# A two-block transformer kernel: the chain behind the last gathered row, the halves of the expert slabs and the last scaling rearranged

## The diff under test

There are four parts.

- Slot 255 is added by VectorE (`add_row`) in place of TensorE. The total, its transposes and the residual are handed on in halves of 512 features.
- The gate slab `S_G2` is stored with its two halves of columns apart and loaded in two transfers. The first waits for the arrival of the last gathered row and not for its dot product.
- Of the expert slabs only the last of each quad is loaded in halves; before it was every slab in buffer 2 or 6. The loop of loads is written out for 24 slabs and not for 8.
- At the end VectorE multiplies the two low halves with the norm's gain before the inverse is known; then ScalarE scales the low halves while VectorE makes the high ones. The queue of SyncE stores the low halves, that of ScalarE the high ones. The division by D moves into the squares.

```diff
def is_added(s):
 
-    return s // TOPK % RH > 0 and s % TOPK in ADDED
+    return s // TOPK % RH > 0 and s % TOPK in ADDED or s == SLOTS_P - 1
 
 
 def added_before(s):
...
g2_diag = [sc0[:, :], peek[:, :]]
         squared = [at(hT, i * 512, 512) for i in range(2 * NT)]
         square_sum = wr[:, 0:2 * NT]
+        low_row = [xT[:, t * 512:(t + 1) * 512] for t in range(NT)]
         M0 = 18688
         nr = NG + NE
         lg = at(big, M0, NT * nr).rearrange("p (t n) -> p t n", t=NT)
...
low, high = slice(0, SLAB // 2), slice(SLAB // 2, SLAB)
 
-            def expert_load(s, n):
+            def expert_load(s, n, halves=False):
 
                 if s == MOE_SLOTS:
                     sp.dma_start(ninth[:, :], w_stream[n]).then_inc(ninth_loaded, 16)
                     return
                 dst = slab[(S_MOE + s) % SLOTS] if s < SLOTS else extra[s - SLOTS]
                 loaded = slab_loaded[(S_MOE + s) % SLOTS] if s < SLOTS else extra_loaded[s - SLOTS]
-                if s in SPLIT:
+                if halves:
                     sp.dma_start(dst[:, low], w_stream[n][:, low]).then_inc(loaded, 16)
                     sp.dma_start(dst[:, high], w_stream[n][:, high]).then_inc(high_loaded[SPLIT.index(s)], 16)
                 else:
                     sp.dma_start(dst[:, 0:SLAB], w_stream[n]).then_inc(loaded, 16)
 
-            sp.wait_ge(dot_ready, SLOTS_P)
+            sp.wait_ge(rows_loaded[(SLOTS_P - 1) % ROWS_IN], 16 * ((SLOTS_P - 1) // ROWS_IN + 1))
             sp.wait_ge(slot_summed, summed_before(SLOTS_P - 3))
-            sp.dma_start(extra[0], w_stream[S_G2]).then_inc(g2_loaded, 16)
+            sp.wait_ge(dot_ready, SLOTS_P - 3)
+            for half in range(2):
+                c = slice(half * SLAB // 2, (half + 1) * SLAB // 2)
+                if half:
+                    sp.wait_ge(dot_ready, SLOTS_P)
+                sp.dma_start(extra[0][:, c], w_stream[S_G2][:, c]).then_inc(g2_loaded[half], 16)
             for n in range(S_OUT2, S_MOE + 2):
                 load(n, n % SLOTS, n - SLOTS + 1)
             sp.wait_ge(bank_filled, UNITS_B1 + UNITS_B2)
...
def expert_rest(r):
 
+                def ends_quad(j):
+                    return j % Q_SLABS == Q_SLABS - 1
+
                 for s in range(MOE_SLOTS):
                     sp.wait_ge(slab_used, r * MOE_SLABS + (S_MOE + s + 1))
-                    expert_load(s, S_MOE + MOE_SLOTS + 1 + s)
-                turns = (MOE_SLABS - FIRST_TURN) // MOE_SLOTS
+                    expert_load(s, S_MOE + MOE_SLOTS + 1 + s, ends_quad(MOE_SLOTS + 1 + s))
+                turns = (MOE_SLABS - FIRST_TURN) // (2 * Q_SLABS)
                 with sp.Fori(0, turns) as i:
-                    for s in range(MOE_SLOTS):
-                        n = i * MOE_SLOTS + (S_MOE + FIRST_TURN + s)
+                    for m in range(2 * Q_SLABS):
+                        n = i * (2 * Q_SLABS) + (S_MOE + FIRST_TURN + m)
                         sp.wait_ge(slab_used, n - MOE_SLOTS + 1 + r * MOE_SLABS)
-                        expert_load(s, n)
-                for n in range(S_MOE + FIRST_TURN + turns * MOE_SLOTS, S_MOE + MOE_SLABS):
-                    sp.wait_ge(slab_used, r * MOE_SLABS + (n - MOE_SLOTS + 1))
-                    expert_load((n - S_MOE - 1) % MOE_SLOTS, n)
+                        expert_load(m % MOE_SLOTS, n, ends_quad(FIRST_TURN + m))
+                for j in range(FIRST_TURN + turns * 2 * Q_SLABS, MOE_SLABS):
+                    sp.wait_ge(slab_used, r * MOE_SLABS + (S_MOE + j - MOE_SLOTS + 1))
+                    expert_load((j - 1) % MOE_SLOTS, S_MOE + j, ends_quad(j))
 
             expert_rest(0)
 
...
sp.wait_ge(slab_used, r * MOE_SLABS + (S_MOE + MOE_SLOTS + 1 - MOE_SLABS))
                     expert_load(MOE_SLOTS, S_MOE + MOE_SLOTS)
                     expert_rest(r)
+
+            for t in range(NT):
+                c = slice(t * D, t * D + 512)
+                sp.wait_ge(low_done, t + 1)
+                sp.dma_start(out[:, c], yfin[:, c]).then_inc(out_stored, 16)
 
 
         @block.gpsimd
...
act.wait_ge(idx_ready, RH + 4)
                     early_out(qT2[0][:, j * T:(j + 1) * T], n=T)
 
-            act.wait_ge(total_turned, 2)
+            act.wait_ge(total_turned, 2 * NT)
             for dst, src in ((bias2, rpb), (wf, w_four), (wr, w_router)):
                 act.dma_start(dst, src).then_inc(small2_loaded, 16)
             norm_root(6, P)
...
for i in range(2 * NT):
                 half, t = i // NT, i % NT
                 act.wait_ge(bank_summed, n_rounds * (4 * QUADS) + (1 + i))
-                nc.scalar.activation(squared[i], bank(4 + 2 * t + half), ACT.Square,
+                nc.scalar.activation(squared[i], bank(4 + 2 * t + half), ACT.Square, scale=D ** -0.5,
                                      accum_out=square_sum[:, i:i + 1]).then_inc(final_squared, 1)
             act.wait_ge(final_inv, 1)
             nc.scalar.activation(final2, final2, ACT.Sqrt).then_inc(final_root, 1)
-            for q in range(OUT_PARTS):
-                act.wait_ge(final_done, q + 1)
-                c = slice(q * 512, (q + 1) * 512)
+            act.wait_ge(final_root, 1)
+            act.wait_ge(low_weighted, NT)
+            for t in range(NT):
+                c = slice(t * D, t * D + 512)
+                nc.scalar.activation(yfin[:, c], low_row[t], ACT.Copy, scale=final2[:, t:t + 1]).then_inc(low_done, 1)
+            for t in range(NT):
+                act.wait_ge(final_done, t + 1)
+                c = slice(t * D + 512, (t + 1) * D)
                 act.dma_start(out[:, c], yfin[:, c]).then_inc(out_stored, 16)
-            act.wait_ge(out_stored, 16 * OUT_PARTS)
+            act.wait_ge(out_stored, 32 * NT)
 
 
         @block.tensor
...
def turn_total(t):
 
-                pe.wait_ge(tile_total, t + 1)
-                for c in range(KD):
-                    ins = nc.tensor.transpose(bank(4 + 2 * t + c // 4, P, c % 4 * P), acc[:, c * P:(c + 1) * P], ident)
-                ins.then_inc(total_turned, 1)
-
+                for half in range(2):
+                    pe.wait_ge(tile_total, 2 * t + half + 1)
+                    for c in range(4 * half, 4 * half + 4):
+                        ins = nc.tensor.transpose(bank(4 + 2 * t + half, P, c % 4 * P), acc[:, c * P:(c + 1) * P], ident)
+                    ins.then_inc(total_turned, 1)
+
+            last_summed = (PICKS - 1, SLOTS_P - 2)
             for s in range(SLOTS_P):
                 t = s // PICKS
                 if not is_added(s):
...
for half in range(2):
                         mm(bank(4 + 2 * t + half), diag[i % DIAGS],
                            uv[s % ROWS_IN][:, D + half * 512:D + (half + 1) * 512], start=s % PICKS == 0,
-                           stop=s % PICKS == PICKS - 1, skip_group_check=True, signal=slot_summed if half else None)
+                           stop=s in last_summed, skip_group_check=True, signal=slot_summed if half else None)
                 if s == query_at(1, 0):
                     pe.wait_ge(norm_done, 4 * KD)
                 for m in range(RH):
...
early_fill([(i * P, P, feature_tile(k_view(S_Q2), j + i, 0)) for i in range(2)])
 
             turn_total(1)
-            pe.wait_ge(g2_loaded, 16)
-            g2 = extra[0].rearrange("p (k n) -> p k n", k=KD)
+            g2 = extra[0].rearrange("p (h k n) -> p h k n", h=2, k=KD)
+
+            def gate_tile(j, t):
+                return feature_tile(g2[:, j // 2], j % 2, t)
+
             u = unit[0]
             unit[0] += 1
             for j in range(4):
-                chain(bank(unit_bank(u), P, j * P), feature_tile(g2, j, 0), bank_filled if j == 3 else None)
+                pe.wait_ge(g2_loaded[j // 2], 16)
+                chain(bank(unit_bank(u), P, j * P), gate_tile(j, 0), bank_filled if j == 3 else None)
                 if j == 1:
                     norm(6, P)
             pe.wait_ge(early_stored, early[0])
...
chain(bank(0, T, j * T), [(const("dch_c"), tCS[:, j * T:(j + 1) * T]),
                                           (const("dch_s"), tCS[:, 512 + j * T:512 + (j + 1) * T])],
                       four_filled if j else None)
-            fill([(j * P, P, feature_tile(g2, j, 1)) for j in range(2)])
+            fill([(j * P, P, gate_tile(j, 1)) for j in range(2)])
             pe.wait_ge(four_stored, 3)
             pe.wait_ge(shift_summed, 1)
             mm(bank(0, nr), ones, shift_sum, start=True, stop=True, signal=shift_filled)
...
pe.wait_ge(shift_ready, 1)
 
             def last_projection():
-                fill([(j * P, P, feature_tile(g2, 2 + j, 1)) for j in range(2)])
+                fill([(j * P, P, gate_tile(2 + j, 1)) for j in range(2)])
 
             attention(1, last_projection)
             pe.wait_ge(head_stored, 2 * UNITS)
...
def expert_high(i, h, r):
 
-                if h is None and i == MOE_SLOTS:
-                    return
                 s, n, before = expert_slot(i, h, r)
-                if s in SPLIT:
```

(46 more changed lines are left out.)

## The program it belongs to

```python
def _peer(...):                       # block one, per block of 128 tokens
    ...
    act = jax.nn.gelu(jnp.einsum('mhkd,md->mhk', expert_u[idx], xb))
    w = (g * act).astype(xb.dtype)
    return jnp.einsum('mhk,mhkd->md', w, expert_v[idx])

x = x + g2 * _peer(...)
...
ux = (rms_norm(x, norm1) * (1 + sc1) + sh1) @ w_in      # block two
...
conv_x = bx * short_conv(cx * hx, w_conv)
x = x + g1 * mix_out(fx, attn_x, conv_x, w_fourier, w_out)
hx2 = rms_norm(x, norm2) * (1 + sc2) + sh2
for e in range(32):
    he = jax.nn.silu(t @ w_gate[e]) * (t @ w_up[e])
    y = y + combine[:, e:e + 1] * (he @ w_down[e])
x = x + g2 * y
return rms_norm(x, norm_final)
```

## The kernel as it stood

| | before |
|---|---|
| time, median of 3 runs | 1662.59 us |
| time of the profiled execution | 1665.38 us |
| span of its profile | 1663.6 us |
| TensorE busy | 1356.7 us (82%) |
| VectorE busy | 779.5 us (47%) |
| ScalarE busy | 452.1 us (27%) |
| GpSimd busy | 312.6 us (19%) |
| moved by DMA | 583.53 MB, mean 351 GB/s |

### Profiler output for the unedited kernel

The page is one execution under the profiler, slowest core; times in us unless marked ns, Lnnn a source line. Parts: engine busy times, 40 slices in busy tenths (PEclk is TensorE's granted clock), DMA queues, the critical chain, the costliest instruction groups (busy, mean ns, idle before and its releaser), DMA issues.

```text
span 1663.6 us, 19162 instructions
## 1 busy us (share of the span) xinstructions
PE 1356.7 (82%) x7116; PEld 780.4 (47%) x7116; DVE 779.5 (47%) x1887; ACT 452.1 (27%) x1233; POOL 312.6 (19%) x272
## 2 busy tenths in 40 slices
PE   5999999999878988779798876799996765676666
PEld 3467886697435554335354542386841221221222
DVE  2102774428787776788878886527320010010001
ACT  2111214312353443455543443215110000000000
POOL 0000000003344434454454444102000000000000
PEclk8999999999999999799999999899997797888798
DMA  9557336937999999999999999853589999999997
GB/s 397 219 199 298 114 112 274 408 131 319 422 420 401 416 407 412 422 403 415 421 411 421 422 422 421 337 180 124 215 338 424 425 427 427 427 427 427 427 427 291
DMA packets 63729, 583.53 MB, mean 351 GB/s; under 512 B 7072, under 2 KB 7456, under 8 KB 8480
## 3 DMA queue, kind: packets, MB, share of 16 engines
q1 hardware_dynamic: 24768, 302.46, 44.2%
q0 software_dynamic: 36864, 268.45, 39.1%
q10 hardware_dynamic: 2016, 11.55, 1.8%
HBM read 581.39 MB, written 1.05 MB: 350 GB/s over the span
## 4 chain that ended last, share of the span: by engine, by line
PE 41%; DMA 39%; DVE 11%; ACT 4%; issue 3%; POOL 1%; SPq 0%; DVEq 0%; ACTq 0%; PEldq 0%; POOLq 0%
PE ps L1071 37%; DMA big<-peer_uv,big 15%; DMA scratch<-w_stream 10%; DMA slab<-w_stream 7%; DMA big<-w_stream 6%; DVE big L2184 4%; POOL big L656 1%; PE ps L1317 1%; PE ps L1325 1%; ACT big L909 1%; ACT big L905 1%; DVE big L2195 1%; DVE stat L2060 1%; DVE big L2132 0%; ACT big L901 0%
## 5 line engine op out<-in xcount | busy, mean ns | idle before, releaser
L1071 PE MATMUL ps<-big 128*128 128x512 f32 (+2 forms) x2058 | 617.0, 561 | 176.6 <-ACT big L909 117.5
L1071 PEld LDWEIGHTS ps<-big 128*128 128x128 f32 (+1 forms) x2058 | 257.9, 176 | 489.0 <-ACT big L909 202.6
L656 POOL DMA_INDIRECT big<-peer_uv,big x256 | 301.6, 1178 | 754.2 <-DVE big L2168 384.8
L2184 DVE CUSTOM_DVE_ANT_0 big<-big 128x1024 f32<-128x1024 f32 x256 | 310.7, 1224 | 126.0 <-DMA big<-peer_uv,big 120.7
L1071 PE MATMUL ps<-xh,slab 128*128 128x128 f32 (+1 forms) x1152 | 171.3, 308 | 1.1 <-ACT xh L706 1.1
L1071 PEld LDWEIGHTS ps<-xh,slab 128*128 128x128 f32 x1152 | 160.1, 196 | 21.1 <-issue 12.1
L1071 PE MATMUL ps<-slab,big 128*32 128x512 f32 x768 | 117.6, 742 | 58.6 <-DMA slab<-w_stream 56.2
L901 ACT ACTIVATE big<-big 128x1 f32<-128x1 f32 x256 | 51.4, 201 | 328.4 <-DVE big L2184 328.0
L2398 DVE TENSOR_TENSOR big<-big,ps 128x512 f32<-128x512 f32 x8 | 5.5, 688 | 235.6 <-PE ps L1071 235.6
L1071 PE MATMUL ps<-slab,xh 128*128 128x256 f32 (+2 forms) x304 | 88.6, 446 | 2.3 <-DMA slab<-w_stream 2.3
L1071 PEld LDWEIGHTS ps<-slab,big 128*32 128x32 f32 x768 | 24.1, 124 | 141.3 <-issue 78.0
(11 more groups left out here) (343 smaller groups left out, 1247.3 us busy)
## 6 DMA issues: line engine op xcount, KB each, us to landing
slab<-w_stream SPq DMA_DIRECT2D x82, 2048.0 KB, 14.7
big<-w_stream SPq DMA_DIRECT2D x36, 2048.0 KB, 32.4
scratch<-w_stream SPq DMA_DIRECT2D x24, 1024.0 KB, 30.6
slab<-w_stream SPq DMA_DIRECT2D x24, 1024.0 KB, 31.5
big<-w_stream ACTq DMA_DIRECT2D x2, 2048.0 KB, 14.9
big<-peer_uv,big POOLq DMA_INDIRECT x256, 11.0
xh<-w_stream SPq DMA_DIRECT2D x1, 2048.0 KB, 7.9
big<-rpb ACTq DMA_DIRECT2D x1, 1536.0 KB, 6.3
```

What stands on the lines that cost most here:

```text
L656: nc.gpsimd.indirect_dma_start(out=uv[b], out_offset=None, in_=peer_uv, in_offset=bass.IndirectOffsetOnAxis(ap=idxu[:, s:s + 1], axis=0)). ...
L1071: ins = nc.tensor.matmul(*a, **kw)
L2184: V.tensor_tensor_reduce(out=u, in0=u, in1=xtok, scale=1.0, scalar=0.0, op0=ALU.mult, op1=ALU.add, accum_out=dots[:, s:s + 1]).then_inc(do ...
```

## On the chip

Change in run time: -0.43%.

The kernel with the change takes 1656.74 us (median of 6 runs, 1655.18 to 1658.0); before, measured beside it, it takes 1662.7 us (6 runs, 1662.58 to 1667.63). The medians differ by 6.0 us (0.36%). The ratio over all these runs is 0.9957 with a 95% interval of 0.9945 to 0.9969, so it puts the gain at 0.43%, or 7.1 us; both lie within the interval.

What follows compares the result with a forecast made beforehand. The prediction took the DMA-bound stream of 96 expert slabs, started after the attention phase, plus a tail as the bound: 1662.6 - 3.4 (front) - 0.8 (stream) - 1.4 (tail) = 1657.0 us, range 1654.0 to 1660.5.

Steps and rivals of the forecast that it cites:

- the front: From the last gathered row to the gate projection: TensorE starts it near 1071.9 to 1072.3, before 1075.52; term -3.4 us.
- That time won in front of the expert stream moves the whole stream: Attention phase before the 96 expert slabs: a microsecond taken out of its chain should move the whole DMA-bound stream.
- That two chains end nearly together, and both must be shortened: Before the projection: first slab half lands about 3.7 us earlier; total starts 1.4 us earlier, first transposes another 0.64 us.
- The stream, forecast at 0.8 us: Loads of expert slabs: two thirds of the split slabs become whole, giving about 2 us or nothing; term -0.8 us.
- The tail, forecast at 1.4 us: Kernel's end: two of VectorE's four scalings (2.73 us) move to ScalarE, gain multiplications into idle time; term -1.4 us.
- the step that was dropped: In the tail: one short step of about 0.2 us goes, counted within the -1.4 us.
- a way in which the kernel could become slower: Front gives nothing and loads cost the stream about 2 us more: 1663.2 us; slower by over 0.2%, chance 0.03.
- a wait that the change leaves in place and that swallows the front: Attention phase or slab prefetch waits for something else that has not moved, so that the front gives nothing.
- dearer loads: In the expert stream: unrolled loads or half-size transfers cost about 2 us more.

## Review

### Why the prediction was right, and where its terms were off

The main cause of the 6.0 us is the front: the chain from the last gathered row to the first product of the second block. With that part alone the kernel took 1656.11 us against 1663.34 us; with everything but that part 1663.06 us against 1665.0 us, which can't be told from no change (ratio 0.9993, 0.9984 to 1.0002). It was forecast at 3.4 us.

**That time won in front of the expert stream moves the whole stream.** This held, to within 0.3 us. The stream is bound by the DMA (share 1.01, 427 GB/s before, 428 after). With the front alone, the stretch from the norm's sums to the first expert product took 134.84 us against 134.50, and the stream behind it 434.10 us against 434.18, though both began earlier.

**That two chains end nearly together, and both must be shortened.** This held, and is the step with most to learn from. Adding the last row on VectorE and handing the total on in halves, with the slab loaded as before, gave nothing (0.9996, 0.9987 to 1.0006): TensorE had its transposes done earlier and then waited 3.79 us for the slab. Loading the slab in halves earlier, with the old row and total, gave part (0.9976): the projection then started 8.09 us behind the last dot product, held by the total. Together it is 5.09 us, against 9.00 us before. That is 3.9 us; 3.4 us were forecast, because the first half was estimated to land 5.3 us behind the last dot product and the projection to start 5.4 to 5.8 us behind it, and both had happened by 5.1 us.

**The clock, which the prediction did not have.** Before, the 32 products of the projection took 5.46 us, after 3.84 us, so that the norm behind them came 1.63 us earlier, on top of the 3.9. Before, TensorE stood still for 1.84 us until the slab came, and its granted clock was 0.50 (1.2 GHz) over the next 3 us; after, it had no wait and 1.00 (2.4 GHz). Of the four traces with the old load of the slab, the three with idle times of 1.84, 2.07 and 3.79 us ahead of the projection show the low clock (5.3 to 6.6 us from projection to norm). The fourth, with 0.86 us, does not (3.68 us), and neither do the traces with the slab in halves, where TensorE does not wait (3.6 to 3.7 us). The Trainium skill, "TensorE: Matmul & The Clock Gate", section "What's actually happening", describes a gate that sets TensorE's clock by how busy the engine has been lately, and halves it when it was idle. These traces agree in kind. But the length of the last wait does not decide alone: in the expert stream of the kernel before, 16 products ran at full clock in 1.92 us behind a wait of 3.04 us, and 16 of the same shape at half clock in 3.64 us behind one of 1.31 us. And in the trace with the wait of 0.86 us the clock had been low just before instead: the last 12 products for the gathered rows took 8.42 us at 0.64, and 7.33 us at 0.77 before. So the 1.6 us are what this pair of traces shows, and not a price that each execution pays. With them the front's worth in the traces is 5.5 us (3.9 + 1.6) where 3.4 us were forecast: the term was too small by 2.1 us.

**The stream, forecast at 0.8 us.** This held nearly as to size, and the gain came with fewer cut slabs, as forecast: 72 slabs take 353.09 us (1284.25 to 1637.34) against 354.25 us (1290.67 to 1644.92), 1.2 us less, and the whole stage is 1.4 us shorter. Over all traces the gain is a little smaller: the stage took 433.0 us on average with the new loads (three traces) and 434.1 us with the old ones (four). With the loads changed alone, 24 slabs took 117.63 us; with the loads as before and the front changed 117.88 us. By an estimate from these two, a slab cut in two costs roughly 0.06 us (0.25 us for 4 fewer in 24), if the loop, which was written out for 24 slabs with the same edit, has no part in it.

**The tail, forecast at 1.4 us: the term that missed.** It was sized by the work that leaves VectorE, 2.73 us to 1.41 us. That work did shrink so, but the end came only 0.42 us earlier behind it, and 0.27 us came from the step that was dropped: 0.7 us in all, half of the forecast. The prediction followed the engines and stopped at them; behind them 1.05 MB of results have to leave. Before, the first stores ran beside the scaling of the later parts, over 1659.18 to 1662.68 us (DMA share 0.86); after, they run over 1651.20 to 1654.20 us (share 0.93). The data begins 1.5 us behind the start of the scaling in both, so only the spreading of the transfer, 3.5 us to 3.0 us, could be saved. That the rate sets the end is read from these windows, not shown: with only half the partitions stored the end stayed where it was, but the rate had fallen too, from 350 to 204 GB/s.

**The sum.** 1657.0 us forecast, 1656.74 us measured. That it came out this close is luck in part, because errors stood against each other. In the traces the terms are 5.5, 1.2 (1.4 in the stream, 0.2 lost ahead of it) and 0.7 us, 7.4 us in all, against 3.4, 0.8 and 1.4 us. The medians differ by 6.0 us, and the ratio over all runs gives 7.1 us. The times can't be split as finely: the front alone gained 7.2 us by its medians, more than the whole change, and in all the traces the last dot product starts anywhere from 1062.60 to 1066.83 us, though the instructions ahead of it hardly differ, and that spread is as large as the spread of each kernel's times.

The prediction also named a way in which the kernel could become slower. One part of it, a wait that the change leaves in place and that swallows the front, was not seen. Neither was the other, dearer loads: the stream got cheaper.

### What to carry to other kernels

When a wait ends, look at what would have ended next: of two chains that ended 1.8 us apart, shortening only the one that ended first gave nothing, shortening only the one that ended last gave part, and both together the whole. A wait of TensorE ahead of a serial chain costs more than its own length if the granted clock is low behind it, so read the clock in the microseconds after the wait, in more than one trace, before you price its removal. At the end of a kernel follow the bytes to the end of the last store: work taken off the engines beside a running transfer is worth only what the transfer gives back.

### What the runs showed of the hardware

- The clock of TensorE was at 0.50 for 3 us or more behind idle times of 1.84 to 3.79 us in this stage, and the same 32 products then took 5.46 to 6.79 us and not 3.74 to 3.84 us. In the expert stream 16 products ran at 1.00 behind a wait of 3.04 us and at 0.50 behind one of 1.31 us, in one and the same trace.
- The gather stage ended at 1063.96, 1066.52, 1066.81 and 1066.83 us in the traces of four kernels whose instructions up to there are the same, 2.9 us apart.
- Stores from 64 partitions ran at 204 GB/s with the DMA engines 0.93 busy, from 128 partitions at 350 GB/s with the same share.
